# A transformer trunk layer on eight cores: second prefix tile normalised while the modulation weights load, third x tile loaded behind the value weights

**Profiler page.** The page is one execution under the profiler, slowest core; times in us unless marked ns, Lnnn a source line. Parts: engine busy times, 40 slices in busy tenths (PEclk is TensorE's granted clock), DMA queues, the critical chain, the costliest instruction groups (busy, mean ns, idle before and its releaser), DMA issues.

```text
span 1857.2 us, 38618 instructions; the slowest of 8 cores (1841.7 to 1857.2 us)
## 1 busy us (share of the span) xinstructions
PE 1703.1 (92%) x13649; PEld 981.9 (53%) x13649; DVE 972.1 (52%) x2637; ACT 816.8 (44%) x1532; POOL 96.3 (5%) x180
## 2 busy tenths in 40 slices
PE   1499968887999999999999999999999999999997
PEld 0255536564555555555555555555555555555443
DVE  2377555665555555556555555555555555544210
ACT  2677634553553355335533553355335533542210
POOL 3110011110000000000000000000000000000000
PEclk9999986887999999999999999999999999999998
DMA  9998576797223422342234223422342234224543
GB/s 191 222 212 188 137 133 183 139 205 203 103 103 126 173 104 103 125 171 103 103 125 171 103 103 126 170 103 103 126 171 103 103 126 159 92 92 143 178 155 123
DMA packets 49545, 260.09 MB, mean 140 GB/s; under 512 B 5712, under 2 KB 9712, under 8 KB 25680
## 3 DMA queue, kind: packets, MB, share of 16 engines
q1 hardware_dynamic: 25872, 172.79, 27.1%
q0 software_dynamic: 23488, 84.84, 20.3%
HBM read 260.99 MB, written 34.48 MB: 159 GB/s over the span
## 4 chain that ended last, share of the span: by engine, by line
PE 77%; DMA 9%; ACT 5%; DVE 5%; issue 4%; POOL 1%; DVEq 0%; ACTq 0%; POOLq 0%; SPq 0%
PE psp L461 23%; PE psp L483 22%; PE psp L235 12%; PE psp L317 6%; PE psp L445 6%; DMA sb_h2T<-w_ada 2%; ACT sb_uT L612 2%; DMA wdn_s<-sb_uT 2%; DMA wdn_s<-sb_fs 2%; DMA wup_s<-sb_fs 1%; PE psp L413 1%; ACT sb_sq L612 1%; PE psp L435 1%; PE psp L425 1%; DVE sb_h2T L937 1%
## 5 line engine op out<-in xcount | busy, mean ns | idle before, releaser
L461 PE MATMUL psp<-sb_h2T,sb_fs 128*128 128x512 bf16 x2048 | 476.9, 380 | 4.9 <-DMA sb_fs<-wup_s 4.9
L483 PE MATMUL psp<-sb_uT,sb_fs 128*128 128x512 bf16 x2048 | 473.5, 379 | 0.0
L461 PEld LDWEIGHTS psp<-sb_h2T,sb_fs 128*128 128x128 bf16 x2048 | 193.1, 98 | 205.8 <-issue 7.1
L483 PEld LDWEIGHTS psp<-sb_uT,sb_fs 128*128 128x128 bf16 x2048 | 193.4, 98 | 201.1
L612 ACT ACTIVATE sb_uT<-psp 128x512 bf16<-128x512 f32 x288 | 171.9, 597 | 244.6 <-PE psp L461 237.8
L942 DVE SCALAR_TENSOR_TENSOR sb_xr<-psp,sb_modT,sb_xr 128x128 f32<-128x128 f32 (+1 forms) x320 | 120.0, 426 | 273.2 <-PE psp L445 148.8
L235 PE MATMUL psp<-sb_win,sb_hT 128*128 128x512 bf16 (+3 forms) x1056 | 236.3, 370 | 0.6 <-DVE sb_vf L947 0.4
L932 DVE TENSOR_TENSOR sb_uT<-sb_uT 128x512 bf16<-128x512 bf16 x256 | 108.4, 424 | 217.0 <-ACT sb_uT L612 216.7
L235 PEld LDWEIGHTS psp<-sb_win,sb_hT 128*128 128x128 bf16 (+1 forms) x1056 | 105.5, 101 | 107.6 <-issue 11.9
L612 ACT ACTIVATE sb_sq<-sb_xr 128x1024 f32<-128x1024 f32 x48 | 99.1, 2064 | 108.8 <-DVE sb_rs L952 88.7
L317 PE MATMUL psp<-sb_hT,sb_win 128*128 128x128 bf16 (+1 forms) x2112 | 129.2, 220 | 0.7 <-DVE sb_G L932 0.5
(11 more groups left out here) (214 smaller groups left out, 1764.3 us busy)
## 6 DMA issues: line engine op xcount, KB each, us to landing
sb_fs<-wup_s SPq DMA_DIRECT2D x64, 1024.0 KB, 4.8
sb_fs<-wdn_s SPq DMA_DIRECT2D x64, 1024.0 KB, 5.2
sb_xr<-xp SPq DMA_DIRECT2D x8, 2048.0 KB, 13.6
sb_xb<-xmb SPq DMA_DIRECT2D x32, 512.0 KB, 6.5
ym<-sb_xr POOLq DMA_DIRECT2D x64, 256.0 KB, 4.5
sb_xr<-xm POOLq DMA_DIRECT2D x12, 1024.0 KB, 7.5
sb_fs<-w_ada POOLq DMA_DIRECT2D x24, 256.0 KB, 42.4
sb_h2T<-w_ada POOLq DMA_DIRECT2D x24, 256.0 KB, 34.4
```

Of the source, the lines that this page charges most:

```text
L461: i = e.matmul(pb, lhsT=fs[q % 2][:, kc, (s % 4) * 128:(s % 4 + 1) * 128], rhs=h2T[u % 2][:, kc, :], start=(kc == 0), stop=(kc == KC - 1))
L483: i = e.matmul(pb, lhsT=w[:, j, :], rhs=uT[:, j, :], start=(j == 0), stop=(j == 31))
```

**Starting point.**

- median of 2 runs: 1856.06 us (1855.95 to 1856.17)
- the profiled execution: 1859.03 us
- its span, slowest core (core 4): 1857.2 us
- spans of the 8 cores: 1841.7 to 1857.2 us
- TensorE (PE) busy: 1703.1 us, 92% of the span
- VectorE (DVE), ScalarE (ACT) busy: 972.1 us, 816.8 us

**Computes.**

```
(sh1, sc1, ga1, sh2, sc2, ga2) = silu(c) @ w_ada + b_ada         # 6 x 1024 per sequence
h  = rmsnorm(x) * (1 + sc1) + sh1
z  = h @ w_in         # mLSTM q, k, v, o-gate, i/f gates; attention q, k, v
h_m  = chunkwise mLSTM (4 heads of 128, state C, n, m)
attn = banded attention over the last 2 chunks (8 heads of 64)
x  = x + ga1 * (concat(h_m * sigmoid(o), attn) @ w_out)
x  = x + ga2 * (relu((rmsnorm(x) * (1 + sc2) + sh2) @ w_up)^2 @ w_down)
```

**Patch.**

- TensorE takes n1p(1) between mod(1) and mod(2), instead of at the head of iteration 0; n1p(0) moves ahead of mod(1).
- ScalarE squares tile 1 directly after tile 0, then does rs(0), rs(1) and pass(0). VectorE sums and multiplies tiles 0 and 1 ahead of the bias additions.
- In iterations 1 and 2 ("late") n1p(t+1) stands behind K(t, 1). ScalarE alternates K copies with the squares of tile t + 2 (three of the four), has rs(t+1) behind K(t, 1)'s copy and sq(t+2, 1), and the whole pass(t+1) behind the last K copy, then sq(t+2, 3). VectorE multiplies tile t + 1 in two halves around `pre_m`.
- In iteration 0 ScalarE squares tile 2 at the end, behind the K copies and pass(1).
- SP waits for the value weights (`ld_wv`) before it issues x tile 2; the two `xb` tiles and x tile 3 stand behind it in the queue.
- Slabs 4 to 7 are multiplied behind tiles 1 to 4 instead of 0 to 3.
- From t = 3 on each iteration has the order of before.

```
-            MODS = {0: [4], 1: [5], 2: [6], 3: [7], 5: [8], 6: [9, 10], 7: [11]}
+            MODS = {1: [4], 2: [5], 3: [6], 4: [7], 5: [8], 6: [9, 10], 7: [11]}
...
-            for j in range(2):
-                mod(j)
+            mod(0)
             n1p(0)
-            for j in range(2, 4):
-                mod(j)
+            mod(1)
+            n1p(1)
+            mod(2)
+            mod(3)
...
-                if t + 1 < NPT:
+                if t + 1 < NPT and t >= 3:
                     n1p(t + 1)
                 pz(t)
...
                     if b == 1:
+                        if t + 1 < NPT and t in (1, 2):
+                            n1p(t + 1)
                         pgates_a(t)
...
-            pre_rs(0)
-            pre_pass(0, 0, KC)
             for b in range(4):
                 pre_sq(1, b)
+            pre_rs(0)
+            pre_rs(1)
+            pre_pass(0, 0, KC)
 
             for t in range(NPT):
                 nxt, nxt2 = t + 1 < NPT, t + 2 < NPT
-                if nxt:
+                late = t in (1, 2)
+                if nxt and t >= 3:
                     pre_rs(t + 1)
                 pre_g(t)
-                if nxt2:
+                if nxt2 and t >= 3:
                     pre_sq(t + 2, 0)
                     pre_sq(t + 2, 1)
...
                     pre_k(t, b)
+                    if late and nxt2 and b < 3:
+                        pre_sq(t + 2, b)
+                    if late and nxt and b == 1:
+                        pre_rs(t + 1)
...
-                    if nxt:
+                    if nxt and not late:
                         pre_pass(t + 1, 2 * b, 2 * b + 2)
+                if late and nxt:
+                    pre_pass(t + 1, 0, KC)
                 if nxt2:
-                    pre_sq(t + 2, 2)
-                    pre_sq(t + 2, 3)
+                    for b in range(0 if t == 0 else 3 if late else 2, 4):
+                        pre_sq(t + 2, b)
...
             for b in range(4):
-                pre_h(0, b)
+                pre_r(1, b)
+            for t in range(2):
+                for b in range(4):
+                    pre_h(t, b)
...
                 pre_nf(t)
-                if nxt2:
+                if nxt2 and t > 0:
                     pre_r(t + 2, 0)
+                if late and nxt:
+                    pre_h(t + 1, 0)
+                    pre_h(t + 1, 1)
                 pre_m(t)
-                if nxt2:
+                if late and nxt:
+                    pre_h(t + 1, 2)
+                    pre_h(t + 1, 3)
+                if nxt2 and t > 0:
                     pre_r(t + 2, 1)
                 pre_g(t)
...
                 e.wait_ge(S("d_hp"), 4 * (t - 2) + 4)
+                if t == 2:
+                    e.wait_ge(S("ld_wv"), 16)
                 e.dma_start(out=xr[t % 2][:], in_=xp_d[t]).then_inc(S("ld_xr%d" % (t % 2)), 16)
```

More of the change, by code:

```diff
@@ L1285, in vector_program @@
             gammas(0, gn1T, 8)
-            for b in range(4):
-                pre_r(1, b)
             for t in range(NPT):
                 nxt, nxt2 = t + 1 < NPT, t + 2 < NPT
+                late = t in (1, 2)
                 pre_z(t)
-                if nxt:
+                if nxt and t >= 3:
                     pre_h(t + 1, 0)
@@ L1296, in vector_program @@
                     r1(ni(0), TS)
+                if nxt and t == 1:
+                    pre_r(2, 2)
+                    pre_r(2, 3)
+                if nxt and t == 2:
+                    pre_r(3, 3)
                 if t > 0:
                     pre_chat(t - 1)
-                if nxt:
+                if nxt and t >= 3:
                     pre_h(t + 1, 2)
@@ L1317, in vector_program @@
                     h1(ni(1), x1v(1), hTk(1), 128)
-                if nxt2:
+                if nxt2 and t > 0:
                     pre_r(t + 2, 2)
                 pre_v(t, 2)
-                if nxt2:
+                if nxt2 and t >= 3:
                     pre_r(t + 2, 3)
                 pre_v(t, 3)
+                if nxt2 and t == 2:
+                    pre_r(t + 2, 3)
+                if nxt2 and t == 0:
+                    pre_r(2, 0)
+                    pre_r(2, 1)
                 for j in MODS.get(t, []):
```

**Effect.** The edit hardly moved the run time (+0.25%).

The changed kernel takes 1860.59 us in the median of 18 runs (1857.05 to 1904.4), the kernel before 1856.17 in 17 runs beside it. The ratio is **1.0025, 95% interval 1.0016 to 1.0033**: 4.6 us slower, clear of noise and far within 2%. The forecast was 7 us slower, 1863. In some executions, such as the one of 1904.4 us, the cores of one die show a lower granted clock and take longer; they are left out of the ratios and of the medians under "The experiments".

A forecast was written before the change was run, and what follows sets the result against it. Core 4's prefix, up to n1p(4), was taken to set the time: K(0) gains 14.6 us, late x tiles and order put n1p(4) at 146.5, 7.9 later; 1859.0 + 7 - 3.0 = 1863 us, range 1852 to 1871.

The forecast's parts named there:

- the second rival: Prefix: late iterations take no more than 21.5 us, so the start's 14.6 us stay; 1842 us; chance 0.05.
- n1p(4) is x tile 3's landing plus 48.7: Prefix: n1p(4) follows x tile 3's landing by 48.7 us, so x tile 3 at 89.9 is break-even.
- x tile 3 lands 29.5 us behind the value weights: SP's queue: x tile 2, two xb and x tile 3 follow the value weights (68.2); x tile 3 in at 97.8.
- No change from the later slabs: Prefix: multiplying slabs one tile later costs nothing; mod(4) and mod(7) take 0.99 us each, beside 1.37 us of idle.
- the landing of the weights: Start, POOL's queue: without SP's transfers, slab 3 lands at 52.4, key weights at 62.5, value weights at 68.2 us.
- the reason given for its time: Start of tile 0: K(0) starts when the key weights land, at 62.5 instead of 77.11, gaining 14.6 us.
- both together: Slowest cores of before, 3 and 4: 5.6 or 7.9 us later, 1860.2 or 1865.1; 7 taken, nearer core 4.
- I expect them to absorb nothing.: Conversion transfers ahead of the first feed-forward matmul move with the prefix's end, so the total moves as n1p(4) does.
- The sign named for this: First feed-forward matmul, at 450.04 before: forecast wrong if it does not move with n1p(4).
- it is given back later: Conversion: transfers of cores running closer together could be quicker, or the wait end first elsewhere; 1856 us; chance 0.08.
- x tile 3 in time: Prefix: x tile 3 in by 87 does not hold up ScalarE; n1p(4) 2.8 us earlier, 1853 us; chance 0.15.
- The page rule that spoke for it: SP's loads: 2.0 us plus bytes over 436 GB/s puts 5.24 MB in after 14 us, at 82.

The follow-up runs named there:

- late order with next to no load wait: Changed kernel without SP's wait for the value weights before x tile 2; ratio to the kernel before 1.0048, slowest n1p(4) 156.09 us.
- the second time: The changed kernel run once more, unaltered, on the chip of later experiments; ratio to the kernel before 1.0037, slowest n1p(4) 147.39 us.
- the squares kernel with late xb: Changed kernel with ScalarE's squares behind rs in iterations 1 and 2 and both xb tiles behind x tile 3; ratio to the kernel before 0.9975.
- the sliver: Changed kernel with x tiles 3 and 4 loaded only in 16 of 4096 columns of each partition; ratio to the kernel before 0.9994.
- the kernel with the early norm, the order of before and xb late: Kernel before with early norm, slabs 4 to 7 one tile later, x tile 3 behind value weights, xb behind x tile 3; ratio 0.9945, median 1850.95 us.

**Why the prediction came out near, and where it was off.**

**Mechanism.** It is as forecast: ScalarE waits for x tile 3 ahead of sq(3,0), shortly again for x tile 4, and what the start gained is gone by n1p(4). The trace shows the waits, 6.55 and 1.68 us on core 5 (some 9 had been forecast for the first); there is one for x tile 2 as well, 4.79 us, which the prediction had not seen. The experiments take away that for x tile 3 alone, then those for x tiles 3 and 4. That the late order is longer in itself, 26 us a round, was said under the second rival. It is more: z(1) to n1p(4), two rounds, take 42 us before, 57 in the late order with next to no load wait (28.5 a round), and 62.8 to 66.0 in the changed kernel. So of the 21 to 24 us that the two rounds lose, 14 to 15 belong to the order and the rest to the loads. On these grounds the second rival, 1842, falls.

**Terms that held.** n1p(4) is x tile 3's landing plus 48.7: on core 5 94.6 to 144.01, 49.4; on core 4 ScalarE starts on the tile at 90.94 and n1p(4) is at 139.69, 48.75. x tile 3 lands 29.5 us behind the value weights: 29.1 on core 5, 28.6 on core 4. No change from the later slabs: 0.9999.

**The term that was mis-sized** is the landing of the weights, above all of the value weights, 68.2 on core 4. It was 14.7 + 47.6 = 62.3, 12.5 us earlier than before instead of 6.6. I had counted what q0 lost beside SP's transfers by its share of the engines, 57.1%, and set its full share at 1; alone it had 116.5% on core 4, and it moved 2.57 MB in the stretch where I reckoned with something like the 2.10 of 60 to 75 us. 3.15 MB of x and xb had cost the weights 12.5 us on core 4, not 6.6. Hence x tile 3 at 90.9 on core 4 instead of 97.8, and n1p(4) at 139.69 instead of 146.5: 1.0 later than before where I had said 7.9.

The same term moved K(0), and with it fell the reason given for its time. The key weights landed at 55.8 on core 4, not at 62.5, and K(0) did not wait for them. z(0) waited for pass(0):

```profile
58.12 0.99 PE L267 MATMUL psp<-sb_wg,sb_uT 128*128 128x8 bf16 x32 [6.61 <-ACT sb_uT L615]
58.97 3.57 PE L235 MATMUL psp<-sb_win,sb_uT 128*128 128x512 bf16 x8
```

So K(0) came 18.1 us earlier on this core, not 14.6, and from K(0) to n1p(4) were 80.7 us, not 84.0 (61.5 before). That core 5's 61.77 is close to the 62.5 is luck: it too stands behind pass(0).

**The choice of the core** covered this up. I took the two slowest cores of before and moved them. What the change did was to draw the cores together: n1p(4) lay at 130.3 to 141.7 before and at 137.8 to 144.4 after, and SP's wait alone does as much, 137.8 to 141.9. Core 3's n1p(4) went from 141.69 to 139.92, core 6's from 130.32 to 140.42, core 2's from 134.18 to 144.38. The slowest is another core, 2.7 us behind the slowest of before, and the total moved by 4.4 to 4.6; the second time it was 5.7 and, through the ratio, 6.9. Which core is late also differs from one profile to the next: with the later slabs alone, whose start is that of before, core 6 has n1p(4) at 141.31 where the kernel before has 130.32. The forecast of 7 for "both together" had no row that said which core would be last; it came near because one error made core 4 too late and the other left out cores 2 and 5. The direction rests on the mechanism, the nearness of 1863 to 1860.6 is luck.

**"I expect them to absorb nothing."** Over all the kernels of the table total and n1p(4) go together (131.27 with -0.55%, 156.09 with +0.48%), but not one to one: +14.4 us there became +9, and the last 3 us of the squares kernel with late xb became nothing. Some of the movement is lost or absorbed between 160 and 450 us. The sign named for this was the first feed-forward matmul. On seven cores it moves within some 3 us of what n1p(4) moves (core 5: 4.6 and 5.7). On core 4, the core of the forecast, it doesn't: n1p(4) is 1.0 us later and that matmul 4.0 us earlier, at 446.05 instead of 450.04:

```profile
446.05 1.89 PE L461 MATMUL psp<-sb_h2T,sb_fs 128*128 128x512 bf16 x8 [0.54 <-DMA sb_fs<-wup_s]
```

Its wait of 4.93 us for the conversion's last transfer is 0.54 now. So this wait did absorb, as the rival "it is given back later" had it, but only there.

**The rivals.** x tile 3 in time was priced at -2.8 us, 1853; the sliver gives a ratio of 0.9994, -1.1 us with an interval from -4.1 to +1.9, which holds it. The page rule that spoke for it (The Trainium skill, DMA: Bandwidth & Descriptors, Anatomy of one DMA: a fit to transfers issued by GpSimd, 2.0 us plus the bytes over 436 GB/s) would have put 5.24 MB in after 14 us, an estimate from that page. The trace has 29.1 us for SP's transfers beside a full q0: here the measurement decides.

**What to carry to other kernels.**

Work that is moved forward is worth what the next late thing allows: before moving it, write down for each tile when its transfer is issued, when it lands and who stands behind it, on the issuing queue and on the consumer. An engine that executes in a fixed order should do what needs a late transfer behind what releases other engines (here the squares behind rs), in the time in which it waits anyway. And a wait that holds a transfer back to protect another costs only if the held one is soon needed: hold back what is needed last (xb, x tile 3), not first (x tile 2).

**What the runs showed of the hardware.**

A plain load cost the casting queue beside it up to twice what its share of the engines said: without the 3.15 MB that SP had moved from 47 to 65 us, the value weights landed some 6 us (core 2) to 14 us (core 3) earlier, 12.5 on core 4, where the shares gave 6.6. Over the eight cores they landed at 71.4 to 75.6 us before and at 60.7 to 65.5 after, 10.9 earlier in the mean. With nothing but SP's wait added they landed at 63.9 to 66.5, with nothing but the later slabs at 72.2 to 77.7.

TensorE's granted clock fell where the late order made it wait. From 77 to 145 us it is 0.79 to 0.87 on the eight cores of the changed kernel; from 77 to 140 us of the kernel before it is 1.00 on cores 0, 4 and 5 and 0.95 to 0.99 on the others. Core 5 of the changed kernel by stretches (PE busy, then the other engines, granted clock, DMA share and GB/s at the end):

```profile
82.00:88.00 6.00, 3.42 (x16) 1.36 (x14) 4.27 (x5) 5.90 (x6) 0.00 (x0) 1.00 1.07 331
88.00:97.00 9.00, 8.11 (x34) 4.52 (x35) 2.38 (x6) 2.45 (x3) 0.00 (x0) 0.62 1.00 197
```

On this core n1p(2) took 2.03 us instead of 1.10, which is the level of 1.2 GHz, behind an idle time of 3.48 us. n1p(4), again behind idle time, took 2.05, and that 0.95 us lies on the chain; it is the same on cores 4 and 6, while cores 0, 1, 3 and 7 have 1.10. The drop is not the late order's alone: in the kernel before n1p(3) took 2.01 us on core 2. In the kernel with the early norm, the order of before and xb late n1p(2) and n1p(4) take 1.10 on every core, but n1p(3) took 1.57 to 1.94 on three.
